# One step of a hybrid decoder layer on 8 cores: readout ahead of the outer products, keys transposed between the gate projections, loads of the first tiles and of the seam in another order

## The chip, the cores and the metric

The kernel runs on the 8 cores of one Trainium2 chip. Every core runs the same program on its own eighth of the batch, and no core talks to another. The metric is the time of one execution in microseconds (us), which is that of the slowest core. A core has five engines with an instruction stream each: TensorE (PE in the profile), VectorE (DVE), ScalarE (ACT), GpSimd (POOL) and SyncE (SP). Streams are held together by semaphores alone. SP and POOL issue the transfers; those of POOL convert f32 to bf16 on the way.

## What is computed

```
proj = rmsnorm(x) @ w_in                     # [q f i g] of HGRN2, [q k v g] of retention, 8 x 512 columns
HGRN2:     f = lb + (1-lb)*sigmoid(f);  S_t = diag(f_t) S_{t-1} + (1-f_t) i_t^T;  o_t = S_t^T q_t
retention: q, k rotated;                S_t = gamma S_{t-1} + k_t v_t^T;          o_t = S_t^T q_t
x = x + concat(norm(o) * silu(g)) @ w_out
up = rmsnorm(x) @ w_ffn_in;  c = conv3(up);  y = rmsnorm(x + (silu(c_g) * c_u) @ w_ffn_out)
outputs: y, the new states of both groups and the last two rows of up, for prompt and sample
prompt 8 x 2048 tokens, sample 128 x 8 tokens; D_MODEL 1024, D_FF 2816, 4 + 4 heads of 128 x 128
```

## The kernel before, in words

A core has 17 tiles of 128 tokens: tile 16 holds its 16 sample sequences and comes first (position 0), tiles 0 to 15 are its prompt (positions 1 to 16). The program has three parts, each written out by hand for each engine; no scheduler changes the order.

**First tiles.** Positions 0, 1 and 2 are projected together, matrix by matrix, as the eight 512-column slices of w_in land: `FA, QA, RQ, RK, VA, VB, GA, GB` in `Win`, each with its semaphore `l_win`. `T1` transposes a normed tile, `Pf`, `Pq`, `Prq`, `Prk`, `Pva`, `Pvb`, `Pga`, `Pgb` are the projections (L869, L880, L888), `PkT` and `Pqk` transpose keys and rotated queries, `Psc` is the scores (L1003). ACT takes the projections out of PSUM: `vax`, `vbx`, `gax` (L1337), `gbx` (L1343), `ktx` (L1352), `qkx` (L1369). POOL issues w_out into `Wout` after it has seen `l_win[GB]`.

**Loop, positions 3 to 16 (14 iterations).** One iteration i works on four tiles at once: it projects tile i, finishes tile i-2 = k (outer products `Pu`, readout `Po`), normalizes and gates it, and projects k1 = i-3 through w_out (`Pog`, `Py`, L1066), adds the residual (`x1x`, L1763) and norms it for the FFN (`sq2`, L1401, `rs2`, L621 on POOL, `xn2x`, `T2`, `h2x`). One unit u of the sample states is done beside it: `so` reads out (L1083, L1085) and `su` forms the outer products of the samples (L1099), into PSUM banks S0 and S1, which the prompt's outer products `Pu` have used just before. So `su` waits until DVE has added these to the state (`Sadd`, L1736). `Po` writes banks O0 and O1, which `Py` has used, so it waits for `x1x`. POOL rotates (`rp`, L632), decays the state (`Sdec`, L666 and L669), turns the statistics of the readout into scales (`mvp`, L644 to L660), on which ACT's normalization `onx` (L1382, L1384) waits, and scales a unit's state (`esc`, L675). A sample state goes through three buffers `Sin`: load (L419), cast to bf16 (L1418), readout, add, scale, store (L428). `load_sin(3)` needs `store_sin(0)` to have landed.

**FFN, four passes s over 4 prompt tiles each.** 22 column chunks c are projected (L1233), convolved (DVE, L1915, L1918) and gated into `actT`; then the down projection (L1208) runs over the chunks into banks S0, S1 and O0 in turn, and DVE adds the residual (L1946), which was loaded back from `x1s` (`load_r`, L524). In pass 0 the last tiles' readout work lies between the chunks (`tail`). The seam is this pass: the w_ffn_in slices take the place of `Win` as that is freed, and w_ffn_out (`Wfo`, L578) comes in five pieces; the last, chunks 19 to 21, waits for h2 of tile 15 to be stored (L441).

Of the kernel before, what the change touches and what calls it, by code (L numbers as in the profile page):

```python
# [48 lines left out]
def build_program():  # L49
# [207 lines left out]

    def xslot(k):
        return (17 if k == 16 else k + 1) % 4
# [96 lines left out]
    with contextlib.ExitStack() as stack:  # L356
# [49 lines left out]
        def sync(e):  # L406
# [48 lines left out]
            e.wait_ge(l_win[GA], 16)  # L455
            load_sin(1)
            e.wait_ge(l_win[GB], 16)
# [38 lines left out]
            e.wait_ge(o_s, 16 * 8)  # L496
            e.dma_start(out=wnf[:], in_=wnf_d).then_inc(l_wnf, 16)
# [27 lines left out]

            for r in range(3):
                load_r(r)
            r = 0
# [36 lines left out]
        def pool(e):  # L565
# [6 lines left out]
            def load_wfi(m):  # L572

                e.dma_start(out=Wfi[:, 2 * m:2 * m + 2].rearrange("p c k a f -> p c (k a f)"),
                            in_=w_fi_d[:, 2 * m + 2:2 * m + 4], max_dma_last_dim=8192).then_inc(l_wfi[m + 1], 16)
# [34 lines left out]
            e.memset(qz[1][:], 0.0).then_inc(p_init, 1)  # L610

# [67 lines left out]
            e.wait_ge(l_win[GB], 16)  # L679
            for hf in range(2):  # L680
                e.dma_start(out=Wout[:, hf].rearrange("p k n -> p (k n)"), in_=w_out_d[:, hf * 4096:(hf + 1) * 4096],
                            max_dma_last_dim=8192).then_inc(l_wout[hf], 16)
            rp(2)
            rsx(3)
# [3 lines left out]
            for i in range(3, 17):  # L688
                k, k1 = i - 2, i - 3
                for u in units(i - 1):  # L690
                    esc(u)
                if i == 16:
                    e.wait_ge(t_f, 17)
                    load_wfi(FA)
                if i + 1 <= 16:
                    rsx(i + 1)
                if k1 >= 0:
                    rs2(k1)
                if i == 16:
# [13 lines left out]
                if i == 16:  # L713
                    for m, t in ((VA, t_va), (VB, t_vb), (GA, t_ga), (GB, t_gb)):
                        e.wait_ge(t, 17)
                        load_wfi(m)
# [131 lines left out]
        def tensor(e):  # L848
# [282 lines left out]
            Pgb(1)  # L1131
            so(0)
# [3 lines left out]
            su(1, 2)  # L1136
            Pqk(2)
            T1(3)
            PkT(2)
            for i in range(3, 17):  # L1140
# [11 lines left out]
                Pq(i)  # L1152
                for u in units(i):
                    su(u, i)
                Po(k)
# [5 lines left out]
                Pgb(i)  # L1161
                Pga(i)
                PkT(i)
# [46 lines left out]
            for s in range(4):  # L1210
                if s > 0:
                    e.wait_ge(l_h2, 16 * s)
                for c in range(22):
# [5 lines left out]
                    for part in (1, 0):  # L1219
# [11 lines left out]
                        for k in range(8):  # L1231
                            w = W01[:, c, k, part, :] if c < 2 else Wfi[:, c - 2, k, part, :]
# [3 lines left out]
                    if q >= 0:  # L1236
# [9 lines left out]
                        for k in range(8):  # L1246
                            w = W01[:, cS, k, pS, :] if cS < 2 else Wfi[:, cS - 2, k, pS, :]
# [39 lines left out]
        def scalar(e):  # L1287
# [172 lines left out]
            qkx(2)  # L1460
            ktx(2)
            onx(0)
            cast(2)
            for i in range(3, 17):
# [18 lines left out]
                gbx(i)  # L1483
                gax(i)
                ktx(i)
# [122 lines left out]
        def vector(e):  # L1608
# [226 lines left out]
            stats(0)  # L1835
            uadd(0)
            uadd(1)
            hTx(3)
# [211 lines left out]
```

## Time and profile before

| | |
|---|---|
| time, median of 3 runs | 948.85 us (948.46 to 950.84) |
| time of the profiled execution | 952.32 us |
| its spans on the cores | 943.0 to 950.6 us; the profile is of core 6, 950.6 us |
| busy on core 6: PE, DVE, ACT, POOL | 881.3, 627.3, 505.0, 375.8 us |
| granted TensorE clock, mean over core 6 | 0.989 |

Times inside the profile are counted from the start of a core's span. A row of a timeline gives the start, the time that the group takes, engine, line, operation, and in brackets how long the engine stood idle ahead of it and who released it. The name behind "<-" is the releaser as the profile infers it.

### The profile page before, as it was taken

How to read it: one execution, taken by the hardware profiler on the slowest of the kernel's cores; microseconds unless marked ns; L12 is line 12 of the kernel's file. 1: busy time of each engine (PE TensorE's matmuls, PEld its weight loads, DVE VectorE, ACT ScalarE, POOL GpSimd, SP SyncE). 2: the span in 40 equal slices, each digit the busy share in tenths (PEclk: the TensorE clock that was granted, in tenths of full speed). 3: DMA queues.
4: the chain of work that ended last, by engine and by line, in shares of the span. 5: the costliest groups of instructions: out<-in, count | busy, mean ns of one | idle time of the engine just before them, and what ended most of it. 6: DMA issues, size and time to landing. Idle time of an engine off the chain costs nothing.

```text
span 950.6 us, 20209 instructions; the slowest of 8 cores (943.0 to 950.6 us)
## 1 busy us (share of the span) xinstructions
PE 881.3 (93%) x5939; PEld 476.1 (50%) x5992; DVE 627.3 (66%) x1089; ACT 505.0 (53%) x1139; POOL 375.8 (40%) x728
## 2 busy tenths in 40 slices
PE   3987899999999999998999899999999999999997
PEld 2654566556656555554444344444444444444443
DVE  1856566767676767677777248885288872788822
ACT  3335666666676766657665125664166641566511
POOL 5015455555444444464543124443044430344401
PEclk9998999999999999999999899999999999999999
DMA  8998343222332233279999431001220011300012
GB/s 178 166 179 161 109 121 112 94 105 106 105 105 105 105 105 105 92 154 163 189 198 191 121 119 51 7 7 46 88 95 7 7 51 68 113 10 4 6 45 110
DMA packets 33208, 92.83 MB, mean 98 GB/s; under 512 B 3536, under 2 KB 9936, under 8 KB 33104
## 3 DMA queue, kind: packets, MB, share of 16 engines
q1 hardware_dynamic: 25776, 63.77, 19.5%
q0 software_dynamic: 7328, 27.79, 18.5%
q8 instruction: 52, 0.85, 0.4%
q14 instruction: 52, 0.43, 0.2%
HBM read 88.68 MB, written 30.65 MB: 126 GB/s over the span
## 4 chain that ended last, share of the span: by engine, by line
PE 41%; DVE 17%; issue 12%; ACT 12%; DMA 10%; POOL 5%; ACTq 1%; DVEq 1%; POOLq 0%; SPq 0%
PE ps L1208 16%; PE ps L888 10%; PE ps L1233 8%; DMA RA_win<-w_in 5%; DVE cc L1915 5%; DVE cc L1918 4%; ACT cc L1562 3%; ACT og L1384 2%; DVE Pc L1654 2%; DVE G L1644 2%; DVE S L1736 2%; PE ps L1066 1%; DMA Wfo<-w_fo 1%; ACT og L1382 1%; ACT ccS L1581 1%
## 5 line engine op out<-in xcount | busy, mean ns | idle before, releaser
L1233 PE MATMUL ps<-h2T,RA_wfi 128*128 128x512 bf16 x1280 | 287.3, 379 | 7.1 <-DVE cc L1918 7.1
L1233 PEld LDWEIGHTS ps<-h2T,RA_wfi 128*128 128x128 bf16 x1280 | 121.7, 98 | 152.1 <-issue 14.9
L888 PE MATMUL ps<-RA_win,hT 128*128 128x512 bf16 x783 | 182.5, 383 | 5.6 <-DMA RA_win<-w_in 3.7
L1208 PE MATMUL ps<-Wfo,actT 128*128 128x512 bf16 x688 | 154.0, 384 | 4.3 <-DMA Wfo<-w_fo 3.3
L1915 DVE SCALAR_TENSOR_TENSOR cc<-ps,convw,cc 128x511 f32<-128x511 f32 x176 | 131.2, 745 | 32.3 <-ACT carry L1567 30.4
L1918 DVE SCALAR_TENSOR_TENSOR cc<-ps,convw,cc 128x510 f32<-128x510 f32 x176 | 131.8, 749 | 19.0 <-DVE cc L1915 0.9
L1562 ACT ACTIVATE cc<-ps,convw 128x512 f32<-128x512 f32 x176 | 132.9, 778 | 20.2 <-PE ps L1233 14.7
L823 POOL TENSOR_TENSOR actT<-cc,sgl 128x512 bf16<-128x512 f32 x88 | 103.0, 1172 | 57.2 <-DVE cc L1918 46.8
L888 PEld LDWEIGHTS ps<-RA_win,hT 128*128 128x128 bf16 x816 | 77.8, 99 | 87.6 <-issue 8.0
L1532 ACT ACTIVATE sgl<-cc 128x512 bf16<-128x512 f32 x88 | 55.4, 630 | 120.8 <-POOL cc L804 101.3
L1208 PEld LDWEIGHTS ps<-Wfo,actT 128*128 128x128 bf16 x704 | 69.5, 99 | 88.1 <-issue 7.3
L1946 DVE TENSOR_TENSOR X<-ps,X 128x512 f32<-128x512 f32 x34 | 23.2, 691 | 111.5 <-PE ps L1208 111.5
L1601 ACT ACTIVATE xj<-X 128x1024 bf16<-128x1024 f32 x16 | 16.9, 1057 | 125.8 <-DVE X L1946 125.8
L804 POOL TENSOR_TENSOR cc<-cc,hl 128x2 f32<-128x2 f32 x132 | 25.7, 195 | 131.3 <-DVE cc L1918 131.3
L1066 PE MATMUL ps<-RA_wout,ogT 128*128 128x512 bf16 x269 | 62.7, 386 | 2.6 <-DMA RA_wout<-w_out 2.4
L1729 DVE TENSOR_TENSOR scm<-ps,cbf 128x1024 bf16<-128x1024 f32 x16 | 19.6, 1224 | 62.5 <-PE ps L1003 62.5
L751 POOL TENSOR_SCALAR st<-st 128x1 f32<-128x1 f32 x16 | 3.0, 190 | 126.1 <-ACT xj L1601 126.1
L1066 PEld LDWEIGHTS ps<-RA_wout,ogT 128*128 128x128 bf16 x272 | 26.7, 99 | 36.5 <-issue 7.6
L869 PE MATMUL ps<-hT,RA_win 128*128 128x128 bf16 x544 | 35.1, 227 | 2.4 <-DVE hT L1615 1.5
L614 POOL TENSOR_SCALAR st<-st 128x1 f32<-128x1 f32 x14 | 2.8, 197 | 84.6 <-ACT xn L1294 84.6
L869 PEld LDWEIGHTS ps<-hT,RA_win 128*128 128x128 bf16 x544 | 33.2, 102 | 2.8 <-issue 2.8
L621 POOL TENSOR_SCALAR st<-st 128x1 f32<-128x1 f32 x17 | 4.8, 282 | 72.3 <-ACT xn L1401 72.1
(186 smaller groups left out, 1359.9 us busy)
## 6 DMA issues: line engine op xcount, KB each, us to landing
RA_wfi<-w_fi POOLq DMA_DIRECT2D x10, 1024.0 KB, 19.8
X<-x SPq DMA_DIRECT2D x18, 512.0 KB, 3.9
x1s<-X SPq DMA_DIRECT2D x17, 512.0 KB, 3.1
X<-x1s SPq DMA_DIRECT2D x17, 512.0 KB, 3.2
RA_win<-w_in POOLq DMA_DIRECT2D x8, 1024.0 KB, 26.3
Sin<-ss SPq DMA_DIRECT2D x16, 512.0 KB, 5.1
nss<-Sin SPq DMA_DIRECT2D x16, 512.0 KB, 3.5
y<-X SPq DMA_DIRECT2D x16, 512.0 KB, 2.6
```

Of the source, the lines that this page charges most:

```text
L804: e.tensor_tensor(out=cv[:, 0:2], in0=cv[:, 0:2], in1=hl[:, gft, :], op=ALU.add).then_inc(p_cv, 1)
L823: e.tensor_tensor(out=actT[:, c, :], in0=cc[f % 4][:], in1=sgl[j % 2][:], op=ALU.mult).then_inc(p_act, 1)
L869: ins = e.matmul(quarter(fbank(i), h), lhsT=Win[:, FA, k, h * 128:(h + 1) * 128], rhs=hT[i % 3][:, k, :], start=k == 0, stop=k == 7)
L888: ins = e.matmul(bank(bk), lhsT=hT[i % 3][:, k, :], rhs=Win[:, m, k, :], start=k == 0, stop=k == 7)
L1066: ins = e.matmul(bank(ybank(k) + hf), lhsT=ogT[:, j, :], rhs=Wout[:, hf, j, :], start=j == 0, stop=j == 7)
L1208: return e.matmul(bank(dbank(nd)), lhsT=lhs, rhs=Wfo[:, c, hf * 512:(hf + 1) * 512], start=c == 0, stop=c == 21)
L1233: ins = e.matmul(bank(f % 4), lhsT=w, rhs=h2T[:, :, k, :], start=k == 0, stop=k == 7)
L1532: e.activation(out=sgl[j % 2][:], in_=cc[f % 4][:], func=AF.Silu).then_inc(a_sgl, 1)
L1562: e.activation(out=cv[:], in_=up, func=AF.Identity, scale=convw[:, 88 + gft:89 + gft], bias=convw[:, 132 + gft:133 + gft]).then_inc(a_cv, 1)
L1915: k = own.mark(e.scalar_tensor_tensor(out=cv[:, 1:512], in0=up[:, 0:511], scalar=w1, in1=cv[:, 1:512], op0=ALU.mult, op1=ALU.add))
L1918: e.scalar_tensor_tensor(out=cv[:, 2:512], in0=up[:, 0:510], scalar=w0, in1=cv[:, 2:512], op0=ALU.mult, op1=ALU.add).then_inc(d_cv, 1)
L1946: e.tensor_tensor(out=Xh, in0=bank(dbank(nd)), in1=Xh, op=ALU.add).then_inc(d_dn, 1)
```

## The change

Nothing is computed otherwise. On PE, `Po(k)` stands ahead of `su(u, i)` in the loop. `PkT(i)` on PE and `ktx(i)` on ACT stand between the two gate projections and their gates. In the first tiles the norm and transpose of position 3 come earlier (`sqx(3)`, `xnx(3)`, `T1(3)`, `hTx(3)`, and on POOL `rsx(3)` ahead of `rp(2)`), w_out is issued by POOL right behind w_in with no wait, and `load_sin(1)` waits for the last slice of w_in in place of the one before it. At the seam SP waits for the last piece of `Wfo` before the three `load_r`, and w_norm_f comes behind these. The slices of w_ffn_in go into the places of `Win` in another order (`wreg`); the FFN's own order is the same.

```diff
@@ sync: first loads
             e.wait_ge(l_win[VB], 16)
             load_x(3)
             load_sin(0)
-            e.wait_ge(l_win[GA], 16)
+            e.wait_ge(l_win[GB], 16)
             load_sin(1)
-            e.wait_ge(l_win[GB], 16)
             load_sin(2)
@@ sync: seam
             store_x1(15)
             store_h2(15)
-            e.wait_ge(o_s, 16 * 8)
-            e.dma_start(out=wnf[:], in_=wnf_d).then_inc(l_wnf, 16)
...
+            e.wait_ge(l_wfo[4], 16)
             for r in range(3):
                 load_r(r)
+            e.wait_ge(o_s, 16 * 8)
+            e.dma_start(out=wnf[:], in_=wnf_d).then_inc(l_wnf, 16)
@@ pool: first tiles
             e.memset(qz[1][:], 0.0).then_inc(p_init, 1)
+            for hf in range(2):
+                e.dma_start(out=Wout[:, hf]...).then_inc(l_wout[hf], 16)
...
             rp(0)
-            e.wait_ge(l_win[GB], 16)
-            for hf in range(2):
-                e.dma_start(out=Wout[:, hf]...).then_inc(l_wout[hf], 16)
+            rsx(3)
             rp(2)
-            rsx(3)
             mvp(0)
@@ pool, i == 16: w_ffn_in slice p goes to Win place wreg(p) = (FA, RQ, RK, QA, VA, VB, GB, GA, 8, 9)[p]
                     e.wait_ge(t_f, 17)
-                    load_wfi(FA)
+                    load_wfi(0)
...
+                    e.wait_ge(t_rk, 17)
+                    load_wfi(1)
+                    load_wfi(2)
                     e.wait_ge(t_q, 17)
-                    load_wfi(QA)
-                    load_wfi(RQ)
-                    load_wfi(RK)
+                    load_wfi(3)
@@ tensor: first tiles
             Pgb(1)
+            T1(3)
             so(0)
             su(0, 1)
             Pgb(2)
             so(1)
             su(1, 2)
+            PkT(2)
             Pqk(2)
-            T1(3)
-            PkT(2)
@@ tensor: loop
                 Pq(i)
+                Po(k)
                 for u in units(i):
                     su(u, i)
-                Po(k)
...
                 Pgb(i)
+                PkT(i)
                 Pga(i)
-                PkT(i)
                 Pqk(i)
@@ scalar: first tiles; in the loop ktx(i) goes ahead of gax(i)
             gax(0)
+            sqx(3)
             gax(1)
             gax(2)
+            xnx(3)
             cast(0)
             gbx(0)
             gbx(1)
-            sqx(3)
             sox(0)
             cast(1)
-            xnx(3)
             gbx(2)
             sox(1)
+            ktx(2)
             qkx(2)
-            ktx(2)
@@ vector: first tiles
             stats(0)
+            hTx(3)
             uadd(0)
             uadd(1)
-            hTx(3)
```

The order of PE in the first iteration of the loop, before: L1031 is `Pu`, L880 `Pq`, L1099 `su`, L1016 and L1018 the 16 matmuls of `Po`, L888 the row projections, L859 and L1044 `T1` and `T2`, L957 `PkT`.

```order
L1031 MATMUL ps<-vv_143,ktok_101 128x128 x8
L880 MATMUL ps<-hT_72,RA_win 128x128 x32
L1099 MATMUL ps<-vblk_89,ktok_102 128x512 x2
L1016 MATMUL ps<-vv_143,scm_112 128x128
L1018 MATMUL ps<-Sb_111,qkT_100 128x128
...
L888 MATMUL ps<-RA_win,hT_72 128x512 x16
L859 MATMUL ps<-cbf_50,xn_71 128x128 x8
L1044 MATMUL ps<-cbf_50,xn_69_118 128x128 x8
L888 MATMUL ps<-RA_win,hT_72 128x512 x16
L957 MATMUL ps<-cbf_50,qkT_100 128x128 x4
```

The same place of the changed kernel, whose lines there stand six further down:

```order
L1037 MATMUL ps<-vv_143,ktok_101 128x128 x8
L886 MATMUL ps<-hT_72,RA_win 128x128 x32
L1022 MATMUL ps<-vv_143,scm_112 128x128
L1024 MATMUL ps<-Sb_111,qkT_100 128x128
...
L1105 MATMUL ps<-vblk_89,ktok_102 128x512 x2
L894 MATMUL ps<-RA_win,hT_72 128x512 x16
L865 MATMUL ps<-cbf_50,xn_71 128x128 x8
L1050 MATMUL ps<-cbf_50,xn_69_118 128x128 x8
L894 MATMUL ps<-RA_win,hT_72 128x512 x8
L963 MATMUL ps<-cbf_50,qkT_100 128x128 x4
L894 MATMUL ps<-RA_win,hT_72 128x512 x8
```

The readout has gone ahead of the two sample outer products, and the key transposes between the two gate projections.

POOL in the first tiles, before: L632 and L633 are `rp(0)`, and again `rp(2)`, L614 and L617 `rsx(3)`, L644 opens `mvp(0)`.

```order
L610 MEMSET qz_88 128x1088
L632 TENSOR_TENSOR qtok_80<-rt_78,rt_79 128x512
L633 TENSOR_TENSOR ktok_102<-rt_78,rt_79 128x512
L681 DMA RA_wout<-w_out 128x2x2048 x2
L632 TENSOR_TENSOR qtok_80<-rt_78,rt_79 128x512
L633 TENSOR_TENSOR ktok_101<-rt_78,rt_79 128x512
L614 TENSOR_SCALAR st_52<-st_52 128x1
L617 TENSOR_TENSOR st_52<-st_52,cst_51 128x1
L644 TENSOR_TENSOR pw_61<-mv_58 128x8
```

The same place of the changed kernel:

```order
L615 MEMSET qz_88 128x1088
L618 DMA RA_wout<-w_out 128x2x2048 x2
L641 TENSOR_TENSOR qtok_80<-rt_78,rt_79 128x512
L642 TENSOR_TENSOR ktok_102<-rt_78,rt_79 128x512
L623 TENSOR_SCALAR st_52<-st_52 128x1
L626 TENSOR_TENSOR st_52<-st_52,cst_51 128x1
L641 TENSOR_TENSOR qtok_80<-rt_78,rt_79 128x512
L642 TENSOR_TENSOR ktok_101<-rt_78,rt_79 128x512
L653 TENSOR_TENSOR pw_61<-mv_58 128x8
```

The two transfers of w_out, and the wait ahead of them, no longer stand between `rp(0)` and the rest.

SP at the seam, before, with what each instruction waits for:

```order
L441 DMA h2s<-h2st_119 128x1024 [waits d_h2]
L497 DMA wnf<-wnf 128x1024 [waits o_s]
L502 DMA scR_128<-sc 128x128 [waits a_xn2,o_x1_1]
L502 DMA scR_129<-sc 128x128
L524 DMA X_45<-x1s 128x1024 [waits a_xn2,o_x1_2,o_x1_1]
L524 DMA X_46<-x1s 128x1024 [waits a_xn2,o_x1_3,o_x1_2]
L524 DMA X_43<-x1s 128x1024 [waits a_xn2,o_x1_0,o_x1_3]
L539 DMA h2T_66<-h2s 128x4x1024 [waits t_up,o_h2]
```

The same place of the changed kernel:

```order
L445 DMA h2s<-h2st_119 128x1024 [waits d_h2]
L503 DMA scR_128<-sc 128x128 [waits a_xn2,o_x1_1]
L503 DMA scR_129<-sc 128x128
L525 DMA X_45<-x1s 128x1024 [waits l_wfo4,a_xn2,o_x1_2,o_x1_1]
L525 DMA X_46<-x1s 128x1024 [waits a_xn2,o_x1_3,o_x1_2]
L525 DMA X_43<-x1s 128x1024 [waits a_xn2,o_x1_0,o_x1_3]
L531 DMA wnf<-wnf 128x1024 [waits o_s]
L543 DMA h2T_66<-h2s 128x4x1024 [waits t_up,o_h2]
```

Everything from the first residual load on now stands behind `l_wfo4`, the semaphore of the last piece of w_ffn_out.

## Rows read from the trace of the kernel before

**Rows 1.** Cores: span and mean granted TensorE clock, of cores 1 and 6.

```profile
core 1: 943.0 us, clock 0.995
core 6: 950.6 us, clock 0.989
```

**Rows 2.** Timeline of PE, core 6, 60 to 120 us.

```profile
67.47 3.61 PE L888 MATMUL ps<-RA_win,hT 128*128 128x512 bf16 x16 [1.70 <-DMA RA_win<-w_in]
...
82.51 0.27 PE L1083 MATMUL ps<-vv,scmS 128*128 128x128 bf16 x1 [2.08 <-ACT Sinb L1418]
...
92.80 3.47 PE L1066 MATMUL ps<-RA_wout,ogT 128*128 128x512 bf16 x8 [2.41 <-DMA RA_wout<-w_out]
```

**Rows 3.** Timeline of ACT, core 6, 98 to 138 us.

```profile
98.09 1.06 ACT L1418 ACTIVATE Sinb<-Sin 128x1024 bf16<-128x1024 f32 x1 [8.76 <-DMA Sin<-ss]
...
100.10 1.04 ACT L1401 ACTIVATE xn<-X 128x1024 bf16<-128x1024 f32 x1
...
112.34 1.14 ACT L1382 ACTIVATE og<-ps,mv 128x128 bf16<-128x128 f32 x4 [2.27 <-POOL mv L660]
...
137.19 1.14 ACT L1382 ACTIVATE og<-ps,mv 128x128 bf16<-128x128 f32 x4
```

**Rows 4.** Timeline of POOL, core 6, 73 to 86 us.

```profile
73.86 0.20 POOL L644 TENSOR_TENSOR pw<-mv 128x8 f32<-128x8 f32 x1
...
81.58 4.19 POOL L675 TENSOR_TENSOR Sin<-Sin,ES 128x1024 f32<-128x1024 f32 x2
```

**Rows 5.** Line L419, the sample-state load issued at 58.8 us: issue to landing.

```profile
DMA to landing us min/median/max: 9.2/9.2/9.2
```

**Rows 6.** Timeline of DVE, core 6: the gating product beside POOL's L675, and alone.

```profile
81.75 2.27 DVE L1755 TENSOR_TENSOR og<-og,sg 128x1024 bf16<-128x1024 bf16 x1
...
115.12 0.69 DVE L1755 TENSOR_TENSOR og<-og,sg 128x1024 bf16<-128x1024 bf16 x1 [2.31 <-ACT og L1384]
```

**Rows 7.** Timeline of ACT, core 6, two iterations of the loop.

```profile
232.58 1.14 ACT L1382 ACTIVATE og<-ps,mv 128x128 bf16<-128x128 f32 x4
...
243.59 1.06 ACT L1401 ACTIVATE xn<-X 128x1024 bf16<-128x1024 f32 x1 [1.63 <-DVE X L1763]
...
255.35 1.03 ACT L1369 ACTIVATE qkT<-ps 128x1024 bf16<-128x1024 bf16 x1
256.26 0.90 ACT L1382 ACTIVATE og<-ps,mv 128x128 bf16<-128x128 f32 x3
```

**Rows 8.** Timeline of POOL, core 6, the ends of `mvp` in the same iterations.

```profile
232.23 0.20 POOL L660 TENSOR_TENSOR mv<-pw,mv 128x4 f32<-128x4 f32 x1
...
255.64 0.20 POOL L660 TENSOR_TENSOR mv<-pw,mv 128x4 f32<-128x4 f32 x1
```

**Rows 9.** Timeline of PE, core 6, the sample outer products of one iteration.

```profile
221.00 0.39 PE L1099 MATMUL ps<-vblk,ktok 32*128 32x512 bf16 x2 [0.40 <-DVE S L1736]
```

**Rows 10.** Timeline of PE, core 6, down projection of pass 0.

```profile
517.73 9.66 PE L1208 MATMUL ps<-Wfo,actT 128*128 128x512 bf16 x44
530.70 2.29 PE L1208 MATMUL ps<-Wfo,actT 128*128 128x512 bf16 x5 [3.31 <-DMA Wfo<-w_fo]
...
561.75 3.62 PE L1233 MATMUL ps<-h2T,W 128*128 128x512 bf16 x16
```

**Rows 11.** Stretch of core 6: busy by engine, PEclk, DMA share, GB/s.

```profile
532.00:534.00 2.00, 1.78 (x5) 0.69 (x5) 0.69 (x1) 0.00 (x0) 0.00 (x0) 0.50 0.06 23
```

**Rows 12.** Timeline of POOL, core 6, the last piece of `Wfo`.

```profile
517.04 0.81 POOL L578 DMA_DIRECT2D Wfo<-w_fo  x1 [7.21 <-DMA h2s<-h2st]
```

**Rows 13.** Line L578, the load issued at 517.0 us: issue to landing.

```profile
DMA to landing us min/median/max: 13.3/13.3/13.3
```

**Rows 14.** Line L524, the three residual loads issued from 508.1 us: to landing.

```profile
DMA to landing us min/median/max: 18.0/20.5/21.1
```

**Rows 15.** The page, DMA issues: KB each, median us to landing.

```profile
X<-x1s SPq DMA_DIRECT2D x17, 512.0 KB, 3.2
```

**Rows 16.** Timeline of ACT on core 1, third normalization of a readout.

```profile
132.28 1.14 ACT L1382 ACTIVATE og<-ps,mv 128x128 bf16<-128x128 f32 x4
```

More of the change, by code:

```diff
@@ L256, in nth, with wreg @@
         return {15: 17, 16: 16}.get(k, k + 1)
+    def wreg(p):
+        return (FA, RQ, RK, QA, VA, VB, GB, GA, 8, 9)[p]
     def xslot(k):
@@ L570, in load_win, with load_wfi @@
                             ).then_inc(l_win[m], 16)
-            def load_wfi(m):
+            def load_wfi(p):
+                m = wreg(p)
                 e.dma_start(out=Wfi[:, 2 * m:2 * m + 2].rearrange("p c k a f -> p c (k a f)"),
-                            in_=w_fi_d[:, 2 * m + 2:2 * m + 4], max_dma_last_dim=8192).then_inc(l_wfi[m + 1], 16)
+                            in_=w_fi_d[:, 2 * p + 2:2 * p + 4], max_dma_last_dim=8192).then_inc(l_wfi[p + 1], 16)
             def load_wfo(j, ca, cb):
@@ L610, in pool @@
             e.memset(qz[1][:], 0.0).then_inc(p_init, 1)
+            for hf in range(2):
+                e.dma_start(out=Wout[:, hf].rearrange("p k n -> p (k n)"), in_=w_out_d[:, hf * 4096:(hf + 1) * 4096],
+                            max_dma_last_dim=8192).then_inc(l_wout[hf], 16)
             def rsx(i):
@@ L678, in pool @@
             rp(0)
-            e.wait_ge(l_win[GB], 16)
-            for hf in range(2):
-                e.dma_start(out=Wout[:, hf].rearrange("p k n -> p (k n)"), in_=w_out_d[:, hf * 4096:(hf + 1) * 4096],
-                            max_dma_last_dim=8192).then_inc(l_wout[hf], 16)
+            rsx(3)
             rp(2)
-            rsx(3)
             mvp(0)
@@ L713, in pool @@
                 if i == 16:
-                    for m, t in ((VA, t_va), (VB, t_vb), (GA, t_ga), (GB, t_gb)):
+                    for p, t in ((4, t_va), (5, t_vb), (6, t_gb), (7, t_ga)):
                         e.wait_ge(t, 17)
-                        load_wfi(m)
+                        load_wfi(p)
             def tail(c):
@@ L1231, in tensor @@
                         for k in range(8):
-                            w = W01[:, c, k, part, :] if c < 2 else Wfi[:, c - 2, k, part, :]
+                            w = W01[:, c, k, part, :] if c < 2 else Wfi[:, 2 * wreg(c // 2 - 1) + c % 2, k, part, :]
                             ins = e.matmul(bank(f % 4), lhsT=w, rhs=h2T[:, :, k, :], start=k == 0, stop=k == 7)
@@ L1246, in tensor @@
                         for k in range(8):
-                            w = W01[:, cS, k, pS, :] if cS < 2 else Wfi[:, cS - 2, k, pS, :]
+                            w = W01[:, cS, k, pS, :] if cS < 2 else Wfi[:, 2 * wreg(cS // 2 - 1) + cS % 2, k, pS, :]
                             ins = e.matmul(quarter(bk, 0), lhsT=w, rhs=h2S[:, k, :], start=k == 0, stop=k == 7)
@@ L1483, in scalar @@
                 gbx(i)
+                ktx(i)
                 gax(i)
-                ktx(i)
                 qkx(i)
```

## Prediction, before the result was known

> **What bounds the kernel now.** I read the cores' spans first, then the chain that ended last, the waits, and timelines of all engines at the three places where the change moves something. The reader is to see that the three have three different limits.
>
> The cores lie 7.6 us apart though they do the same work [rows 1]. Core 1 starts its third normalization of a readout at 132.28 us, core 6 at 137.19 [rows 3, 16]: 4.9 us of the spread is there by then, and it comes from transfers. In the first tiles PE waits 1.70 for the last slice of w_in, 2.08 for a cast sample state, 2.41 for the second half of w_out, and the matmuls behind that run at half speed (8 in 3.47 us, against 16 in 3.61) [rows 2]. ACT stands 8.76 us before it can cast the fourth sample state, so the first square for the FFN norm starts only at 100.10 us [rows 3]. That state is late because its buffer is stored late, since POOL scales it at 81.58, behind a `mvp` that it began at 73.86 [rows 4].
>
> In the loop TensorE looks like the bound, as the chain of waits crosses it, but it is not alone. ACT's normalization begins at 232.58, when POOL has just ended `mvp` (232.23 + 0.20, and 0.15 for the semaphore) [rows 7, 8]. From there to the next square of the FFN norm (243.59) it is 11.0 us through ACT and DVE, and from there through POOL's `rs2`, `rp`, `Sdec` and `mvp` back to ACT 12.7 us [rows 7]. These two make up the whole period of 23.7, and no matmul is in them. In the next iteration POOL is done at 255.84, could release ACT at 255.99, and ACT starts at 256.26, since its copy of the rotated queries and keys (255.35) comes last [rows 7, 8]. So PE and ACT's evacuations bind there by only 0.27 us.
>
> At the seam PE waits 3.31 us for the last piece of `Wfo`, and then runs at 1.2 GHz (granted clock 0.50) until about 536 us [rows 10, 11]. That piece was issued at 517.04, after 7.21 us of waiting for the h2 store, and took 13.3 us [rows 12, 13], with three residual loads of 512 KB that took 18.0 to 21.1 us in flight beside it [rows 14].
>
> **Loop: readout first, keys between the gates.** On PE the swap removes the 0.40 that `su` waits for `Sadd` [rows 9]: 16 matmuls of the readout cover it. The added wait of `Po` is that for `x1x`, which already ends ahead of `Sadd`, behind 32 matmuls of `Pq`; I cost it at nothing, and without that cover it would be some 0.5 us an iteration. `ktx` goes into a gap of ACT, so the copy of the queries ends about 0.5 us earlier relative to POOL. But the circle through DVE, POOL and ACT keeps every instruction. What is gained is only where ACT came after POOL: 6 of the 12 steady iterations look like the one at 256.26, the other 6 like that at 232.58 with nothing to give. 6 x 0.27 = **1.6 us**, bounds 0 and 2.5 (should the circle shorten by some 0.1 as well).
>
> **First tiles.** (a) With one 512 KB load less beside it the last slice of w_in lands earlier; three such loads lay beside the last two slices. The wait was 1.70 [rows 2], so the gain is 0 to 1.7; I take 1.2, PE at 66.3. (b) w_out streams right behind, and its wait of 2.41 goes. (c) The square of tile 3 moves from behind four gates to behind the first, so POOL passes `rsx(3)` and begins `mvp` some 7 us before 73.86 [rows 4] (my estimate: the statistics of tile 0 are ready then). The sample state is scaled and reloaded as much sooner, which takes most of the 8.76 us [rows 3]. (d) What is late next is the second sample state. Its load now starts when w_in is in, at 66.1, instead of 58.8, beside the stream of w_out. The nearest row, the same load beside w_in, took 9.2 us [rows 5], so it lands at 75.3; the cast (1.06 [rows 3]) ends at 76.4. PE could have used it at 72.9: from 66.3 it has two projections (3.6 [rows 2]), 24 small matmuls and two wide ones (1.3), and one projection more (1.8). PE waits 3.5 us, and ACT's whole queue behind the cast (gate, copies, normalization, cast 2, tanh) waits with it. From there: one gate, one output, two copies and the transposes between them, 3.6 us, give a normalization at 80.0. From a normalization to the next square it is 11.0 in the loop [rows 7], and one more cast of 1.1 lies in it here: 92.1. For the half clock that such waits bring, 2.0, between 0 and 4. The square is at 94.1 instead of 100.10: **6.0 us**, on core 6. Bounds: 0, if the third state is as late too, and 9.5, if the second is not late and the clock stays. Core 1 is 4.9 us ahead of core 6 now; it would gain 1.1.
>
> The rule on these transfers is in the Trainium skill, "DMA: Bandwidth & Descriptors", section Queues, rings and completion order: each DMA engine takes turns between the rows that have work, a packet at a time. By it one state's load, with fair turns against w_out's stream, would land in about half of the time that the row has, some 5 us by this estimate; then (d) would cost 3.5 us less. The row of 9.2 us speaks against it, and the sum goes by the row.
>
> **Seam.** Gone from beside the last piece are 1.5 MB of residuals and 0.5 MB of w_norm_f. PE wants the piece at 530.70 - 3.31 = 527.4; it must come 3.0 us sooner. The 2 MB had to pass the same engines within the 25 us around it, so I take 5 us sooner, landing at 525.5. The stage took 561.75 - 517.73 = 44.0 us [rows 10]. At the pace of its first 44 matmuls (0.216 us apart) its 176 take 38.0. Gain **6.0 us** on core 6. Without the fall of the clock it would be the 3.3 of the wait alone. The price: the first residual is issued at 525.5 and lands after 3.2 us [rows 15], 528.7; the first bank is full at 528.1, so DVE is 0.6 late, and PE needs that bank again after 2 x 9 more matmuls, at 532.0. Nothing is paid; the cover is 2.6 us. w_norm_f and the next h2 load come about 9 us later, to stages 15 and 30 us off. The new order of the w_ffn_in slices changes places, not times: POOL still reaches those issues behind `rs2`.
>
> **Sum.** Against the profiled execution (952.32; its span 950.6 and 1.7 around it): 952.3 - 1.6 - 6.0 - 6.0 = 938.7. That execution is 3.5 above the median, and part of what the change removes is lateness that a median run has less of. For the middle between core 1 and core 6 the terms are 3.6 (of 1.1 and 6.0), 1.6 and 4.7 (of 3.3 and 6.0): 948.85 - 9.9 = 939.0. Both ways agree. I predict **939 us**.
>
> **Rivals.**
> 1. *The second state lands in time*, as turn-taking between queues would have it: 3.5 us less and the clock partly stays, 939 - 3.5 - 1.0 = 934.5. For it: the order of turns is not seen in the profile, and w_in's stream ran beside other loads when the row was taken.
> 2. *The first tiles only trade waits*: the third state, queued behind the second and beside w_out, is late as well, ACT stands before cast 2, and the 3.6 are gone: 942.6. For it: every sample load beside a POOL stream took 9 us and more. Against: it has until 82.
> 3. *The seam stays late*, as the last piece is held by the h2 store (7.21 [rows 12]) and by the pieces ahead of it on POOL's queue, not by the loads: 948.85 - 5.2 = 943.7, and 942 if half is gained. Against: 2 MB are gone from its side.
> 4. *The circle of the loop grows.* DVE's tile work (hT, h2, qz, vblk) moves some 0.6 us forward beside POOL's `mvp`. Where such work met POOL once, a product took 2.27 us instead of 0.69 [rows 6], 1.6 more. If every iteration met one new collision on POOL's path, 14 x 1.6 = 22 would be lost and 8.3 won: 963. It decides from (9.9 / 14 =) 0.7 us an iteration on. Against: the same pairs overlap now, with POOL's small operations 0.2 to 0.4 us long. The Trainium skill, "GPSIMD Engine Reference", section Key points, has the rule: POOL shares its SBUF interfaces with VectorE and contends with instructions that have two SBUF inputs. The 2.27 agrees.
> 5. *Nothing to see*: rivals 2 and 3 together, and no gain in the loop: 949.
>
> **Chances.** Forecast (937 to 941) 0.50, rival 1 0.15, rival 2 0.14, rival 3 0.10, rival 4 0.04, rival 5 0.07. A measurement of this kernel can tell about 0.3%, 2.8 us, from no change. Faster by more: forecast and rivals 1 to 3, 0.89; within: rival 5, 0.07; slower: rival 4, 0.04. The range 932.5 to 944.5 takes in the bounds of the first tiles (-3.5 more, or none) and rivals 1 to 3.
>
> **What would show it.** In the changed profile: PE's wait for `Wfo` gone and the stage at 38 us with no dip of the clock; the loop's period 23.6 with every normalization 0.15 behind POOL's `mvp`, and no wait of L1105 for DVE; no wait for w_out; PE and ACT standing 3 to 4 us for the second `Sin` between 73 and 77 us; spans of the cores 2 to 3 us apart instead of 7.6. The prediction is wrong if the loop's period falls by 0.4 us or more (then PE bound it after all, and the time is 935 or less), if the third `Sin` is waited for, or if DVE's residual add holds PE at 532 us.

## The result: 940.4 us, and where the 9 us came from

The changed kernel took 940.36 us (median of four, of which three took 939.9 to 940.62) against 949.65 us for the kernel before: a ratio of 0.9899, 95% interval 0.9882 to 0.9916. In some executions part of the cores run at a lower granted clock (the fourth here took 1028.96 us), and the segments are taken from cores without this, as are the ratios but for one that is marked. The forecast was 939. The profiled execution took 940.1 us, its slowest core, 7, 938.6 us.

To see where the time went I cut each core's span at five instructions: the first, second, third and fourteenth normalization of a readout (`onx`), and the two ends of the first down projection. Means over the eight cores, in us, one profiled execution each:

| stretch | before | after | forecast gain | gain |
|---|---|---|---|---|
| start to third normalization | 134.05 | 132.45 | 3.6 | 1.6 |
| third to fourteenth normalization (11 iterations) | 262.18 | 260.40 | 1.6 for the whole loop | 1.8 |
| from there to the down projection | 118.27 | 117.81 | | 0.5 |
| down projection of pass 0 | 43.15 | 38.07 | 4.7 | 5.1 |
| the rest | 388.90 | 389.06 | 0 | -0.2 |

These are single executions, and the stretches differ in how well they repeat. Over all the kernels below whose first tiles are as before, the first stretch took 134.05 to 136.13 us (mean of four 134.97), and over the five with the new ones (the changed kernel twice, the first tiles' part alone, residuals early, `mvp` first) 132.45 to 135.13 (mean 134.01): the gain there is some 1.0, known to about 1 us. The down projection took 41.8 to 43.9 (mean of four 42.8) with the old seam. The loop's stretch repeats within 0.05 us.

The cores came together: they lay 7.6 us apart [rows 1], now 1.7 us. The first and last of them after:

```profile
core 4: 936.9 us, clock 0.994
...
core 7: 938.6 us, clock 0.997
```

**First tiles.** TensorE on core 7 after. The start of the slice behind the last piece of w_in answers to 67.47 of [rows 2], the wait at the sample's readout to the 2.08 there; the projection through w_out has no wait any more.

```profile
68.17 3.61 PE L894 MATMUL ps<-RA_win,hT 128*128 128x512 bf16 x16 [1.92 <-DMA RA_win<-w_in]
...
80.58 0.27 PE L1089 MATMUL ps<-vv,scmS 128*128 128x128 bf16 x1 [5.70 <-ACT Sinb L1424]
...
93.02 3.62 PE L1072 MATMUL ps<-RA_wout,ogT 128*128 128x512 bf16 x16
```

ACT on core 7 after, in the same stretch. Where it stood 8.76 us for the fourth sample state [rows 3], it no longer stands; it stands 6.02 for the second instead.

```profile
79.17 1.06 ACT L1424 ACTIVATE Sinb<-Sin 128x1024 bf16<-128x1024 f32 x1 [6.02 <-DMA Sin<-ss]
...
97.53 1.06 ACT L1407 ACTIVATE xn<-X 128x1024 bf16<-128x1024 f32 x1 [1.40 <-DVE X L1769]
```

The two loads issued by SP at 68.1 and 68.5 us, core 7, issue to landing; the shorter is the second state's. It was 9.2 us beside w_in [rows 5].

```profile
DMA to landing us min/median/max: 10.9/13.4/15.8
```

POOL on core 7: `mvp` of the first tile begins 6.4 us earlier than on core 6 in [rows 4]; in the mean over the cores it is 7.9 us (66.1 against 74.0).

```profile
67.48 0.21 POOL L653 TENSOR_TENSOR pw<-mv 128x8 f32<-128x8 f32 x1 [0.56 <-DVE mv L1754]
```

**Loop.** The waits on core 7 between 100 and 405 us (total, times, longest). From the third on, every normalization now waits for POOL's `mvp`, and TensorE in turn for the gated readout; its wait for `Sadd` [rows 9] is gone.

```profile
ACT og L1388 <- POOL mv L669: 11.1, 12, 1.4
...
PE ps L1058 <- DVE og L1761: 10.0, 12, 1.3
```

**Seam.** TensorE's down projection on core 7 in one piece, 38 us, at full clock; the piece of `Wfo` issued at 510.35 against 517.04 [rows 12], and landed in 8.9 us against 13.3 [rows 13].

```profile
511.71 38.15 PE L1214 MATMUL ps<-Wfo,actT 128*128 128x512 bf16 x176
...
549.69 3.62 PE L1239 MATMUL ps<-h2T,W 128*128 128x512 bf16 x16
```

```profile
DMA to landing us min/median/max: 8.9/8.9/8.9
```

The price of the seam is larger than its row said. DVE's first residual add on core 7 (first line) stands for the loaded residual until 525.02, and on core 3 this reaches TensorE (second line):

```profile
525.02 1.29 DVE L1952 TENSOR_TENSOR X<-ps,X 128x512 f32<-128x512 f32 x2 [7.00 <-DMA X<-x1s]
```

```profile
525.48 23.90 PE L1214 MATMUL ps<-Wfo,actT 128*128 128x512 bf16 x110 [0.75 <-DVE X L1952]
```

### The profile page after: what moved, and what is told of

Same layout as the page of the kernel before. It is cut to its first block, busy times and chain, and to the rows that moved or that the text cites. A ratio compares the mean times of both kernels' runs of the same rounds, so it can differ in the third digit from the quotient of the medians.

```text
span 938.6 us, 20262 instructions; the slowest of 8 cores (936.9 to 938.6 us)
## 1 busy us (share of the span) xinstructions
PE 877.9 (94%) x5992; PEld 473.0 (50%) x5992; DVE 623.8 (66%) x1089; ACT 506.7 (54%) x1139; POOL 375.7 (40%) x728
## 4 chain that ended last, share of the span: by engine, by line
PE 34%; DVE 16%; POOL 14%; issue 13%; ACT 12%; DMA 8%; ACTq 1%; POOLq 1%; DVEq 1%; SPq 0%
PE ps L1214 17%; PE ps L1239 12%; DMA RA_win<-w_in 5%; DVE cc L1921 4%; DVE cc L1924 3%; ACT cc L1568 3%; POOL S L675 2%; ACT og L1390 2%; POOL mv L667 2%; PE ps L894 2%; DVE Pc L1660 2%; DVE G L1650 2%; DMA Sin<-ss 2%; ACT og L1388 2%; POOL qtok L641 1%
## 5 line engine op out<-in xcount | busy, mean ns | idle before, releaser
L894 PE MATMUL ps<-RA_win,hT 128*128 128x512 bf16 x816 | 189.1, 379 | 5.2 <-DMA RA_win<-w_in 5.2
L894 PEld LDWEIGHTS ps<-RA_win,hT 128*128 128x128 bf16 x816 | 75.9, 98 | 87.6 <-issue 9.9
L1735 DVE TENSOR_TENSOR scm<-ps,cbf 128x1024 bf16<-128x1024 f32 x16 | 19.6, 1223 | 58.8 <-PE ps L1009 58.8
L757 POOL TENSOR_SCALAR st<-st 128x1 f32<-128x1 f32 x16 | 3.0, 190 | 120.8 <-ACT xj L1607 120.8
L623 POOL TENSOR_SCALAR st<-st 128x1 f32<-128x1 f32 x14 | 2.8, 198 | 102.9 <-ACT xn L1300 102.9
L1621 DVE TENSOR_TENSOR hT<-ps,small 128x1024 bf16<-128x1024 bf16 x17 | 20.8, 1224 | 22.0 <-PE ps L865 21.9
```

What stands on the lines that cost most here:

```text
L894: ins = e.matmul(bank(bk), lhsT=hT[i % 3][:, k, :], rhs=Win[:, m, k, :], start=k == 0, stop=k == 7)
```

## The experiments

Three things were open. Do the three parts add, and what is each worth? Why did the first tiles give 1.6 us instead of 3.6? And is it POOL's circle that bounds the loop, as the forecast said, or TensorE? The theory was: three separate limits, POOL's circle in the loop, the transfer of the second sample state in the first tiles, the residual loads at the seam. The rivals: TensorE bounds the loop and an order of its matmuls is worth what it waits; w_in and w_out set the first tiles whatever the order; w_norm_f or the h2 store makes the last piece of `Wfo` late. The runs were made on other occasions than the result, where the kernel before took 951.5 to 951.9 us; each ratio is to its own runs of before.

| kernel | time, us | ratio (95%) | to 3rd onx | 3rd to 14th | down |
|---|---|---|---|---|---|
| before, seam's part | 946.46 | 0.9947 (0.9934 to 0.9960) | 134.86 | 262.19 | 38.04 |
| before, loop's part | 950.04 | 0.9984 (0.9975 to 0.9993) | 136.13 | 261.00 | 41.78 |
| before, first tiles' part | 950.68 | 0.9994 (0.9984 to 1.0003) | 135.13 | 262.14 | 42.40 |
| before, readout swap alone | 950.44 | 0.9981 (0.9962 to 1.0001) | 134.85 | 260.96 | 43.86 |
| after, again | 943.92 | 0.9917 (0.9903 to 0.9931) | 134.25 | 260.42 | 37.94 |
| after, residuals early | 948.26 | 0.9957 (0.9939 to 0.9975) | 134.56 | 260.41 | 42.06 |
| after, second state at GA | 941.43 | 0.9887 (0.9874 to 0.9900) | 131.62 | 260.39 | 38.06 |
| after, w_out behind 2nd state | 945.14 | 0.9925 (0.9912 to 0.9938) | 133.95 | 260.97 | 37.93 |
| after, mvp first | 936.03 | 0.9828 (0.9811 to 0.9845) | 133.67 | 252.81 | 38.05 |
| mvp first and state at GA | 931.41 | 0.9784 (0.9771 to 0.9797) | 129.26 | 252.82 | 37.98 |
| the same, loop's part undone | 945.11 | see below | | 264.97 | |
| the same, Prq(3) first | 931.33 | 0.9779 (0.9750 to 0.9809) | 129.85 | 252.81 | 37.98 |

### The three parts alone

The seam alone, on the kernel before:

```diff
             store_h2(15)
-            e.wait_ge(o_s, 16 * 8)
-            e.dma_start(out=wnf[:], in_=wnf_d).then_inc(l_wnf, 16)
...
+            e.wait_ge(l_wfo[4], 16)
             for r in range(3):
                 load_r(r)
+            e.wait_ge(o_s, 16 * 8)
+            e.dma_start(out=wnf[:], in_=wnf_d).then_inc(l_wnf, 16)
```

> The kernel before with the seam's part alone: SP waits for the last piece of Wfo ahead of the three residual loads, and w_norm_f is loaded behind them. If the loads beside the last piece made it late, PE's wait for Wfo goes and the first down stage takes 38.1 us in place of 43.2 (mean over the cores), with first tiles and loop as before: 944 us, 4.5 to 5.5 less. If the h2 store or POOL's queue holds the piece, the wait stays above 2 us and the time within 1.5 us of before. If the three parts only pay together, the sum of the three parts' gains is clearly below the 9 us of the whole.

The ratio 0.9947 is 5.0 us, and no core waits for `Wfo`. On core 7:

```profile
516.33 38.41 PE L1209 MATMUL ps<-Wfo,actT 128*128 128x512 bf16 x176
```

The loop's part alone (`Po` ahead of `su`; `PkT` and `ktx` between the gates):

> The kernel before with the loop's part alone: the readout ahead of the samples' outer products, keys transposed and copied between the gates. If POOL's scales end every iteration and PE and ACT bound only every second one by 0.27 us, the loop is 1.6 to 2.3 us shorter and the time 946.7 to 947.3. If PE bounds every iteration, all of the 0.40 that it waited for DVE comes back, 14 times: 943. If the loop's gain in the changed kernel came from better first tiles, nothing: 949.

0.9984 is 1.5 us; 1.2 of it lies in the 11 iterations of the segment. TensorE did not get its 0.40 back in each: 943 was refuted.

The first tiles' part alone:

> The kernel before with the first tiles' part alone (position 3 normed and transposed earlier, w_out issued without a wait, second sample state after the last slice of w_in). By the segments of the changed kernel: the first normalization 4.7 us later, the step to the second 5.7 us shorter, the third 0.6 shorter, so 1.6 us less in the mean, and the slowest core gains 1 to 3: 946 to 948. If the first normalization is again near 83.5 us on all cores, the late second state is of this part alone and not of the others. The rival is the 3.6 us that was forecast: 945.2.

0.9994, that is 0.6 us and no difference that this measurement can tell. The first normalization starts at 85.8 us in the mean and the next comes 25.5 later: the same picture as in the changed kernel. So the late second state belongs to this part. The product of the three ratios is 0.9925; the whole gave 0.9899 and 0.9917 in its two measurements. The sum of the parts is lower than both, but each ratio is known to about 0.001 only: within their intervals the parts add.

### Which load made the seam late

```diff
-            e.wait_ge(l_wfo[4], 16)
             for r in range(3):
                 load_r(r)
+            e.wait_ge(l_wfo[4], 16)
             e.wait_ge(o_s, 16 * 8)
             e.dma_start(out=wnf[:], ...)
```

> The changed kernel with the three residual loads issued ahead of the wait for the last piece of Wfo again, and w_norm_f still behind it. If the 1.5 MB of residuals are what made the piece late, PE's wait comes back (1 to 3 us) and the stage takes 40 to 42 us: 2 to 4 us over the changed kernel. If it was w_norm_f (which stood ahead of them and waited for the states' stores), the stage stays at 38.0 and the ratio at 0.992.

The stage takes 42.06 us and all cores wait for `Wfo` again, 1.3 to 4.4 us. With w_norm_f out of the way and the h2 wait as long as ever, the piece takes 14.5 us instead of 8.9, so it is the 1.5 MB of residuals. Over the cores the piece takes 13.6 to 16.3 us here, 8.7 to 10.3 in the changed kernel, and 13.3 to 15.6 in the kernel before, where w_norm_f lay beside it too: w_norm_f adds nothing that shows. TensorE on core 4, and the landing of the piece there:

```profile
512.31 9.88 PE L1214 MATMUL ps<-Wfo,actT 128*128 128x512 bf16 x45
526.03 30.12 PE L1214 MATMUL ps<-Wfo,actT 128*128 128x512 bf16 x131 [3.84 <-DMA Wfo<-w_fo]
```

```profile
DMA to landing us min/median/max: 14.5/14.5/14.5
```

### The second sample state

The changed kernel once more, as yardstick for the next three:

> The changed kernel once more, unedited, so that the three below have their own yardstick on the same chip. Its ratio to before should lie in the interval already measured, 0.988 to 0.992. If the parts simply add (0.9947, 0.9984 and 0.9994 give 0.9925), it should come out at the upper end or above, near 0.9925.

0.9917, within the first expectation and near the second. Then the state's load where it had been:

```diff
             load_sin(0)
-            e.wait_ge(l_win[GB], 16)
+            e.wait_ge(l_win[GA], 16)
             load_sin(1)
+            e.wait_ge(l_win[GB], 16)
             load_sin(2)
```

> The changed kernel with the second sample state loaded after the slice GA again, as before. If its late start is what TensorE and ACT stand 5.7 us for, the state lands by 70, the stand goes, the last slice of w_in comes about 1 us later, and the first normalization moves 4 to 5 us forward: 936. If w_out's stream beside it is the reason, it still lands 10 us and more after its issue, but has 9 us more: the stand goes as well, so this tells only where the time goes. If the next load (the third state, or w_out itself) takes its place, the step to the second normalization grows by as much: 940.

The ratio falls by 0.0030, 2.5 us in time. The first normalization moves from 85.3 to 79.3 us, but the second follows after 28.0 instead of 25.2. The last slice of w_in lands at 68.6 us in the mean against 68.0. The load issued at 59.2 us now takes 15.1 us (core 7), as w_out's stream follows w_in's without a gap, and ACT waits 0.84 for it:

```profile
74.44 1.06 ACT L1425 ACTIVATE Sinb<-Sin 128x1024 bf16<-128x1024 f32 x1 [0.84 <-DMA Sin<-ss]
```

Both halves of the expectation came true, and so half of the gain is left. To see whether w_out's stream is what makes the load long, it is held back until the load is in:

```diff
@@ pool
             e.memset(qz[1][:], 0.0).then_inc(p_init, 1)
-            for hf in range(2):
-                e.dma_start(out=Wout[:, hf]..., in_=w_out_d[...]).then_inc(l_wout[hf], 16)
...
             mvp(0)
+            e.wait_ge(l_sin[1], 16)
+            for hf in range(2):
+                e.dma_start(out=Wout[:, hf]..., in_=w_out_d[...]).then_inc(l_wout[hf], 16)
             Sdec(1)
```

> The changed kernel with w_out issued by POOL only when the second sample state has landed, behind mvp(0). If w_out's stream makes that load 10.9 us long, it lands in about 5 us, near 73, and TensorE does not stand for it (first normalization 4 to 5 us earlier); w_out lands some 6 us later, at 80 and 90, which its first use at 93 just covers: 936. If the load is long for another reason (the third state and the slice's tail beside it), it stays above 9 us and nothing is gained: 940 or more, as w_out is later.

The load of the state, issued at 67.8 us, now lands in 5.2 us (core 7; the longer is the third state's):

```profile
DMA to landing us min/median/max: 5.2/5.6/6.1
```

The first normalization comes at 77.7 us in the mean, 7.6 earlier. But w_out is then late, on this core by 2.60 us, on core 0 by 4.60, and the clock falls behind that wait (8 matmuls in 3.53 us):

```profile
93.94 3.53 PE L1072 MATMUL ps<-RA_wout,ogT 128*128 128x512 bf16 x8 [4.60 <-DMA RA_wout<-w_out]
```

The time is 945.14 against 943.92 of the yardstick, where 936 was expected: nothing gained, as w_out was not covered. The cause of the 10.9 us is shown: w_out's stream. The kernel before says the same. There the third state's load was issued at 67.4 us and w_out at 67.9 (core 6), only 13 packets of POOL's queue ran from 68 to 74, and the load landed in 6.4 us. In the changed kernel the two queues shared the transfer engines like this while the two states were on their way (core 7, 68 to 80 us; q0 is POOL's queue, q1 SP's; packets, MB, share of the 16 engines' time):

```profile
q0 software_dynamic: 379, 1.48, 77.0%
q1 hardware_dynamic: 220, 0.80, 25.4%
```

SP's queue got a quarter of the time, not half, and a packet of POOL's queue took 1.8 times as long as one of SP's. So in the first tiles moving one transfer forward moves another back.

### What bounds the loop

```diff
@@ pool, loop
                 rp(i)
+                mvp(k)
                 if k + 1 < 16:
                     Sdec(k + 1)
-                mvp(k)
```

> The changed kernel with POOL's mvp(k) ahead of Sdec(k+1) in the loop. In the changed kernel ACT's normalization waits 0.95 to 1.4 us for mvp in every iteration and TensorE then 0.85 for DVE's og. If this circle through POOL bounds the loop and TensorE does not, mvp ends some 2 us earlier, ACT starts behind its copy of the queries, the period falls from 23.7 by 0.85 to about 22.9, and the time by 10 to 12 us, to 929. If TensorE bounds the loop, nothing changes: 940. A rival in between: the later Sdec now makes the readout of the next tile or DVE's Sadd wait, and half is given back: 935.

The period falls from 23.67 to 22.98 us (252.81 / 11), the ratio to 0.9828. ACT on core 7: the normalization follows the copy of the queries at once.

```profile
226.57 1.02 ACT L1375 ACTIVATE qkT<-ps 128x1024 bf16<-128x1024 bf16 x1
227.49 1.14 ACT L1388 ACTIVATE og<-ps,mv 128x128 bf16<-128x128 f32 x4
```

POOL on core 7: `mvp` ends at 226.29, and the decay begins behind it, where no other engine stands for it.

```profile
226.09 0.20 POOL L669 TENSOR_TENSOR mv<-pw,mv 128x4 f32<-128x4 f32 x1
226.25 1.90 POOL L675 TENSOR_TENSOR S<-S,E 128x1024 f32<-128x1024 f32 x1
```

So POOL's circle bounded the loop of the changed kernel. The gain, 7 us, is less than the 10 to 12 expected, and it is spread unevenly: the first five of the 11 iterations give 1.3 us (118.1 to 116.8), the last six 6.3 (142.3 to 136.0, a period of 22.7). In the first five POOL still has sample states to scale (`esc`). With `mvp` first that scaling falls beside DVE's gating product, which then takes 1.2 to 2.1 us instead of 0.69, and TensorE waits for it, some 2.8 us over the five and never in the last six. Core 7 in one of the five (POOL's scaling, DVE's product, TensorE's wait), and the product after them:

```profile
159.85 1.89 POOL L684 TENSOR_TENSOR Sin<-Sin,ES 128x1024 f32<-128x1024 f32 x1
160.78 1.52 DVE L1761 TENSOR_TENSOR og<-og,sg 128x1024 bf16<-128x1024 bf16 x1
162.44 0.61 PE L1058 MATMUL ps<-cbf,og 128*128 128x128 bf16 x8 [0.53 <-DVE og L1761]
...
253.64 0.69 DVE L1761 TENSOR_TENSOR og<-og,sg 128x1024 bf16<-128x1024 bf16 x1
```

The time of the rival in the expectation, 935, nearly came, but not by its mechanism: nothing but POOL's own cast waits for the later decay. Then with the second state at GA as well:

> The changed kernel with both edits: mvp(k) ahead of Sdec(k+1), and the second sample state loaded after the slice GA. The first was worth 6 to 7 us beyond the changed kernel. If the gains add, another 3 to 4 us come on top: a ratio to before of 0.979 (932 against 952). If DMA sets the first tiles whatever the order, 0.983 as without the second edit.

The two add: 931.41 us, 12.5 less than the yardstick in the same session. TensorE is busy 98% of a stretch of the loop, so its own work is the next limit. Its row (busy PE, PEld, DVE, ACT, POOL; clock; DMA share; GB/s), core 0 of this kernel, and below it that of the changed kernel:

```profile
200.00:300.00 100.00, 98.11 (x895) 61.46 (x893) 73.88 (x147) 73.19 (x150) 47.54 (x85) 1.00 0.32 100
```

```profile
200.00:300.00 100.00, 95.61 (x886) 60.25 (x885) 68.27 (x136) 68.08 (x135) 50.61 (x95) 1.00 0.35 109
```

### The loop's part, split and at another limit

The readout swap alone on the kernel before, without the keys:

```diff
                 Pq(i)
+                Po(k)
                 for u in units(i):
                     su(u, i)
-                Po(k)
```

> The kernel before with the readout ahead of the samples' outer products alone, no change to the keys. If POOL's scales end every iteration, the 0.40 us that TensorE no longer waits for DVE gains nothing, and the loop segment stays at 262.2 us; the gain of 1.2 us of the loop's part is then all from the keys, which bring ACT's last copy forward. If TensorE bounds the iterations, it is this swap that gives the gain, 0.40 each: 257. In time both lie within 0.3% of before, and the segments of the profile have to tell.

This expectation failed. The segment takes 260.96 us, as with both edits (261.00): the swap gives all of the gain and the keys none. ACT on core 0 of this kernel waits for POOL in both kinds of iteration already:

```profile
228.31 1.14 ACT L1382 ACTIVATE og<-ps,mv 128x128 bf16<-128x128 f32 x4 [0.98 <-POOL mv L660]
...
251.76 1.14 ACT L1382 ACTIVATE og<-ps,mv 128x128 bf16<-128x128 f32 x4 [0.54 <-POOL mv L660]
```

With the keys moved too, these waits are 1.23 and 0.79: the copy comes 0.25 us earlier, into slack. Now both edits undone where POOL no longer bounds:

```diff
@@ mvp first, second state at GA, and:
-                Po(k)
                 for u in units(i):
                     su(u, i)
+                Po(k)
@@ also PkT and ktx back behind the second gate projection and its gate
```

> The faster kernel (mvp ahead of Sdec, second sample state after GA) with the loop's part of the change undone. If an edit of TensorE's order is worth what TensorE waits only once nothing else bounds the loop, undoing it costs far more here than the 1.5 us that it gave before: TensorE waits 0.40 for DVE again in each iteration with a sample unit and ACT's copy is 0.5 later, so the period grows by 0.3 to 0.5 and the time by 4 to 6 us over the faster kernel, 936 against 931. If the circle through POOL is still near, or the wait is covered, 1.5 us or less: 933.

The loop's part is worth far more here than the 4 to 6 us expected. Three executions took 944.8, 945.1 and 946.1 us; the segments are of cores 0, 1, 6 and 7. The segment takes 264.97 us against 252.82, a period of 24.1 against 23.0, and the time is 13.7 us longer. TensorE on core 0 has three gaps per iteration, ahead of the samples' outer products, of the readout and of the scores:

```profile
265.25 0.39 PE L1106 MATMUL ps<-vblk,ktok 32*128 32x512 bf16 x2 [0.49 <-DVE S L1743]
265.83 0.22 PE L1023 MATMUL ps<-vv,scm 128*128 128x128 bf16 x1 [0.19 <-issue]
...
277.51 0.61 PE L1010 MATMUL ps<-qkT 128*128 128x128 bf16 x8 [0.37 <-issue]
```

and its busy share falls to 94%:

```profile
205.00:305.00 100.00, 93.81 (x854) 59.44 (x864) 71.51 (x139) 68.94 (x142) 47.79 (x83) 1.00 0.32 100
```

The ratio on record, 0.9961 (0.9913 to 1.0008), counts an execution of 958.3 us too; the median of these three over that of before, 951.75, is 0.993. The same edits are worth 1.5 us behind POOL's circle and about 13 us without it. The three gaps add up to 1.05 of the 1.1 us an iteration; their split between the swap and the keys was not tried.

But the 264.97 us say one thing more: this is longer than the 262.18 of the kernel before. The segment by both orders, in brackets its first five and last six iterations (the kernel at the lower left also has the other parts of the change and the state at GA, which move this segment by less than 0.1 elsewhere in the table):

| POOL's order | TensorE's and ACT's order of before | with the loop's part |
|---|---|---|
| decay first | 262.18 (119.0 + 143.1) | 260.40 (118.1 + 142.3) |
| `mvp` first | 264.97 (122.3 + 142.7) | 252.81 (116.8 + 136.0) |

In the last six iterations either edit alone takes off 0.4 to 0.8 us, and both together 7.1. So in the kernel before it was not POOL's circle alone that bounded the loop: TensorE's order, with its three gaps (0.48, 0.16 and 0.37 from 266 us on, core 0 of before), had the same length, some 23.8 us an iteration, and cutting either leaves the other. In the first five iterations `mvp` first even costs 3.2 us with the old order; there the gating product takes 1.4 to 2.7 us beside POOL's scaling. `mvp` first on the kernel before itself, with nothing else changed, was not run.

### One more wait in the first tiles

```diff
                 Psc(i - 1)
+                if i == 3:
+                    Prq(i)
                 for u in units(i):
                     so(u)
-                Prq(i)
+                if i > 3:
+                    Prq(i)
```

> The faster kernel with one more edit: in iteration 3 alone the projection Prq(3) stands ahead of the sample readout so(2), so that 1.9 us of matmuls cover TensorE's wait of 2.5 for the cast that stands behind the first normalization. If that wait is on the path, the step from the first to the second normalization falls from 26.5 to about 24.7 and the time by 1.5 to 2, to 929.5. If the transfer of the fourth sample state or DVE ends that iteration, nothing: 931.

931.33 against 931.41 in another session: no difference. TensorE's wait for the cast shrinks from 2.51 to 1.25 us (core 7), but ACT then stands longer for the fourth sample state, whose buffer must be stored and loaded first:

```profile
93.34 1.06 ACT L1428 ACTIVATE Sinb<-Sin 128x1024 bf16<-128x1024 f32 x1 [5.03 <-DMA Sin<-ss]
```

In the kernel without this edit the same wait is 1.64. The gain goes into the chain of that state's transfers.

## Why the prediction was right, and where it was not

The time, the sign and the three places were right; the sizes were right in two of them and the first tiles were not. The forecast is a ratio of 0.9896, and the two measurements gave 0.9899 and 0.9917, so the close hit of the first is in part luck: the parts measured alone add up to 7.1 us, against 9.9. By its steps:

**Loop.** The term of 1.6 us was measured at 1.8 in the segment and 1.5 for the part alone. That POOL's circle bounds it after the change is shown: from the third on every normalization waits for `mvp`, and only another order on POOL brought the period clearly below 23.67. Before the change TensorE's order was a limit of the same length, as the 0.27 us of the prediction's own rows hints, and `mvp` first without the swap and the keys brought nothing. Two details were wrong. The gain was put down to the copy of the queries, brought forward by `ktx`; it is the swap that gives it, since TensorE no longer stands for `Sadd` and everything behind it comes earlier, and the keys add nothing. And `mvp` comes 0.7 to 1.4 us behind the copy after the change, not level with it, so PE and ACT have slack there; a shorter way to it on POOL was worth 7 us.

**Seam.** Forecast 4.7, measured 5.1 and 5.0 alone, and 4.8 against the mean of all old seams. Rival 3 is refuted: POOL still waits 6.34 us for the h2 store on core 7, and yet no core waits for the piece. The step that gave the residuals a landing of 3.2 us failed: the page's median is over all 17 such loads, and these three, issued together, took 5.3, 6.6 and 8.8 us on core 7. The cover of 2.6 us was used up and on one core exceeded by 0.75, which is one of the prediction's own signs of being wrong; it did not cost the term.

**First tiles.** Here the sum was mis-sized: 3.6 against 1.6 in the two profiled executions, 1.0 over all of them, and 0.6 in time for the part alone, which cannot be told from nothing. Its terms:

- (a) the last slice of w_in landed 0.7 us earlier in the mean (66.6 against 67.3), not 1.2, and in the later runs the first tiles' part alone did not bring it forward at all (68.6, against 68.5 of the loop's part alone).
- (b) and (c) held: no wait for w_out, `mvp` 7.9 us earlier in the mean, no stand for the third or fourth state.
- (d) the second state took 10.9 us instead of the 9.2 of the row that was used, and PE waited 5.70 instead of 3.5; the first normalization began at 83.5 us in the mean, not at 80.0. The row was of a load beside w_in's last two slices; beside w_out and the third state it is longer, and with w_out held back 5.2. The rule quoted from the Trainium skill ("DMA: Bandwidth & Descriptors", Queues, rings and completion order), that each engine takes turns between rows that have work, a packet at a time, gave an estimate of some 5 us; this the trace does not bear out while w_out streams. The estimate took equal turns for equal time, and a packet of w_out's queue took 1.8 times as long; the profile does not show the order of the turns, so the rule itself is neither shown nor refuted. Rival 1 (it lands in time) is refuted; rival 2 (waits only traded) is half true, and the experiment that holds w_out back shows how: the state's gain is w_out's loss.

The mean over the cores fell by 8.8 us, against the 9.9 of the sum: 2.0 less in the first tiles, 0.2 and 0.4 more in the loop and at the seam, and 0.3 more elsewhere. The medians differ by 9.3; that the slowest core gains more than the mean when the cores come together fits this, but was not tested.

**Rival 4**, the growing contention of DVE and POOL, did not come with this change: the loop became shorter, and the gating product took 0.69 to 0.76 us in that stretch. It came with the next edit, `mvp` first, in the five iterations where POOL scales a sample state.

## What to carry to other kernels

Where a circle of waits through a slow engine has the same length as the bottleneck's own order, an edit of either alone is worth little, and of both together much: 1.8 and -2.8 us alone, 9.4 together. Do not drop an edit because it gave nothing while the other limit stood. On the slow engine look for what stands ahead of the result that others wait for but has time itself, here the decay ahead of the scales, and then ask what the moved work will run beside. Price a moved transfer by a row that has the same neighbours in flight, not by the median of its kind: here 3.2 us became 5.3 to 8.8, and 9.2 became 10.9. And after moving a transfer forward in a phase that streams all the time, name the one that is pushed back.

## What the runs showed of the hardware

A load of 512 KB from SP's queue took 5.2 us with only one more such load beside it, 10.7 to 11.7 us (seven cores; the eighth shows one of the two loads) beside the 2 MB of w_out, which POOL had issued 46 us earlier, and 15.1 us when it was issued 9 us ahead of the end of w_in, with w_out right behind. The stream itself was hardly shortened by holding the load back: the last slice of w_in moved by 0.5 us. Behind a stand of 5.70 us TensorE's granted clock was 0.56 and 0.58 in the two stretches from 80 to 84 us, near the lower of its two levels (1.2 GHz), and full (2.4 GHz) from 84 us on; core 7 after, columns as above:

```profile
80.00:82.00 2.00, 1.42 (x11) 0.98 (x11) 0.00 (x0) 0.91 (x3) 0.00 (x0) 0.56 1.04 235
82.00:84.00 2.00, 2.00 (x22) 1.81 (x21) 1.65 (x4) 0.81 (x3) 0.22 (x1) 0.58 0.97 292
84.00:86.00 2.00, 2.00 (x36) 1.79 (x32) 0.32 (x1) 2.00 (x6) 2.00 (x1) 1.00 0.76 292
```
